# One more landing place for expert weights in the second layer: 4096 arena columns lent to the weight ring for a single load

## The chip, the cores and the metric

The kernel runs on one NeuronCore of a Trainium2 chip. The metric is the device time of one execution in microseconds, lower is better; the time quoted for a kernel is the median of its runs. All data is float32.

## What is computed

The reference is two transformer blocks with latent tokens (256) and context tokens (256), model width 1024. The first block has two layers; each has a mixer (Fourier, global and window attention, gated merge, output projection) and then a mixture of 16 experts. In the second layer only the latent tokens go through the experts, so each expert sees 32 rows:

```
def expert_choice_ffn(h, w_router, w_gate_e, w_up_e, w_down_e):
    cap = CAPACITY_FACTOR * N // N_EXPERTS          # 32 rows per expert
    aff = jax.nn.softmax((h @ w_router), axis=-1)
    top_aff, top_idx = lax.top_k(aff.transpose(0, 2, 1), cap)
    xg = h[bidx, top_idx]
    a = jnp.einsum("becd,edf->becf", xg, w_gate_e)  # 16 experts, 1024 x 1024 each
    u = jnp.einsum("becd,edf->becf", xg, w_up_e)
    out = jnp.einsum("becf,efd->becd", jax.nn.silu(a) * u, w_down_e) * top_aff[..., None]
    return jnp.zeros_like(h).at[bidx, top_idx].add(out)
```

The second block (one layer: gated linear attention, a state space scan, an output projection, a dense feed-forward) follows.

## The kernel before

All weights are read from HBM once, in pieces of 2 MB that fill one slot of 4096 columns on 128 partitions. The slots are the four of `weight_ring` and, in the expert stages only, a fifth one that is cut from the `arena` tile at column 12288. The class `Slots` deals them out in turn; TensorE's program and SyncE's program each run their own copy of it, so that both agree on the slot of every load. `add(r, takes)` lets slot `r` join the turn after so many more loads, `drop(r)` takes it out. `load` (line 1856 onward) makes SyncE wait until the load that had the slot before has been read (`released`), or, for the arena slot's first load, until the arena part itself is free (`extra_free`), and then issues the DMA (L1865). SyncE's queue is in order: a load that waits holds back all that stand behind it.

Stage by stage, for the second layer's experts (`experts(1)`): for each expert, two `gate_up` calls (half 0 and half 1 of the contraction, L1620 in `gate_up_lone`, a gate load and an up load each) and one `down` (L1664, two loads). TensorE's order is `gate_up(0,0)`, `gate_up(0,1)`, then for each expert e: `gate_up(e+1,0)`, `turn_hidden(e)`, `gate_up(e+1,1)`, `down(e)`. SyncE's order is the four loads of expert 0, then for each e the four of expert e+1 and the two `down` loads of e, and after e = 2, 3, 4 and 5 one load each for the second block's context part (`context_piece`). A `gate_up` with half 0 and the first half of a `down` release their slots through the semaphore `half_read`, the others through `fullD`.

The text counts the loads of this stage from 0: loads 0 and 1 are gate and up of expert 0, half 0; 2 and 3 its half 1; 4 and 5 expert 1, half 0; 6 and 7 its half 1; 8 and 9 expert 0's down; 10 and 11 expert 2, half 0; and so on to 98 and 99, the down of expert 15. Loads 0 to 3 use the four ring slots, load 4 the arena slot, and load 5 the slot of load 0. From then on load n waits for the release of load n-5. Loads 100 to 103 are the first four of the second block, which runs with the four ring slots alone.

In the arena, columns 4096 to 8191 hold the merged mixer result `m_sum` until TensorE has turned it (`turn_streams`, L1220), and from `context_piece(1)` on the context part's tiles (`hTc`, `xbc_c`).

Of the kernel before, what the change touches and what calls it, by code (L numbers as in the profile page):

```python
# [29 lines left out]
HD = 64  # L30
EPS = 1e-6
RING = 4
POOL = 4
SLOT = KD * 512
SCALE = HD ** -0.5
# [82 lines left out]
class Slots:  # L118
# [3 lines left out]
    def __init__(self):  # L122
        self.turn, self.taken, self.holder = list(range(RING)), 0, {}
        self.joins = {}

    def take(self):
        if self.taken in self.joins:
            self.turn.insert(0, self.joins.pop(self.taken))
        r = self.turn.pop(0)
        self.turn.append(r)  # L130
        before = self.holder.get(r)
        self.holder[r] = self.taken
        self.taken += 1
        return r, before

    def add(self, r, takes):

        self.joins[self.taken + takes] = r

    def drop(self, r):  # L140
        self.turn.remove(r)
# [6 lines left out]
def build(nc: bass.Bass, A, out):  # L148

    with ExitStack() as ctx:  # L150
# [149 lines left out]
        extra_free = {}  # L300
# [7 lines left out]
            return slice(k, D, KD)  # L308

        def slot(r):  # L310
            return ring[:, r, :] if r < RING else area(12288, SLOT)

        def wide(r):
            return slot(r).rearrange("p (k n) -> p k n", n=D)
# [882 lines left out]
        def _(pe):  # L1197
# [110 lines left out]
            def mixer(l):  # L1308
# [78 lines left out]
                pe.wait_ge(S("m_ready"), due("m_ready"))  # L1387
                turn_streams(m_sum, list(own))
                if l:
                    extra_free[1, RING] = ("m_ready", 2)  # L1390
                pe.wait_ge(S("mT_ready_dve"), due("mT_ready_dve", 4))
                pe.wait_ge(S("mT_ready_act"), due("mT_ready_act", 4))
# [169 lines left out]
            def experts(l):  # L1562
# [220 lines left out]
                late_job = T.n["freeD"]  # L1783
                pair = next_pair(0)
                slots.add(RING, 4 if l else 6)
                pe.wait_ge(S("freeD"), POOL + low_dve)
                pe.wait_ge(S("freeA"), POOL + low_act)
                gate_up(0, 0, pair)
# [58 lines left out]
        @block.sync  # L1847
        def _(sp):
            T = Tally()
            due = T.step  # L1850

            slots = Slots()
            layer = [0]

            def load(*pieces):

                r, before = slots.take()
                if before is not None:
                    signal, jobs = released[before]
                    sp.wait_ge(S(signal), jobs)  # L1860
                elif r >= RING:
                    signal, jobs = extra_free[layer[0], r]
                    sp.wait_ge(S(signal), jobs)
                for dst, src in pieces:
                    sp.dma_start(dst(r), src).then_inc(S(f"slot_landed{r}"), 16)  # L1865

            def load_cols(w, c0, c1):
                wd = c1 - c0
                load((lambda r: slot_view(r)[:, :, 0:wd], big(w, c0, c1)))

            def load_mod_step(cur, turned):
                if cur:
                    w = LAYERS[cur[0]]["w_mod"][:, cur[1] * D:cur[1] * D + D].rearrange("(h k p) n -> h p k n", h=2, p=P)
                    for half in range(2):
                        load((lambda r: wide(r), w[half]))

            def load_outer():

                w = A["w_in_2"][0]
                load((lambda r: slot_view(r)[:, :, 0:272], big(w, B_X + 512, B_END)),  # L1880
                     (lambda r: slot_view(r)[:, :, 288:320], big(w, B_LR, B_Z)))

            for step in EARLY_STEPS:
                load_mod_step(*step)

            sp.wait_ge(S("gate_rows_clear"), 1)
            for l, L in enumerate(LAYERS):
                for g in range(2):
                    for n in range(2):
                        src = L["b_mod"][L["row"], (2 + 3 * g) * D + 512 * n:(2 + 3 * g) * D + 512 * n + 512]  # L1890
                        q = 64 * g + 32 * n
                        sp.dma_start(gate_rows[q:q + 2, l, :], src.partition_broadcast(2)).then_inc(S("gate_bias_landed"), 16)
            for l in range(DEPTH):
                w = A["w_in"][l]
                for u in range(3):
                    load_cols(w, 512 * u, 512 * u + 512)
                    if l == 0 and u == 1:
                        sp.dma_start(const[:, P:], A["const"][:, P:]).then_inc(S("const_landed"), 16)
                if l == 0:
                    for dst, src in small_loads[1]:  # L1900
                        sp.dma_start(dst, src).then_inc(S("smalls_landed_1"), 16)
                for step in LATE_STEPS[l].values():
                    load_mod_step(*step)
                wb = {"w_br_fourier": 2, "w_br_global": 4, "w_br_window": 2}
                for n in range(2):
                    for b, (name, k) in enumerate(wb.items()):
                        load_cols(w, Z_W + b * D + n * 512, Z_W + b * D + n * 512 + 512)
                        wn = A[name][l][:, n * 512:n * 512 + 512]
                        if b == 0:
                            load((lambda r, k=k: slot_view(r)[:, 0:k, :], wn.rearrange("(k p) n -> p k n", p=P)))  # L1910
                        else:
                            load(*((lambda r, k=k, o=o: slot_view(r)[HD * o:HD * o + HD, 0:k, :],
                                    wn[HD * k * o:HD * k * (o + 1), :].rearrange("(k p) n -> p k n", p=HD)) for o in range(2)))
                for n in range(2):
                    load_cols(A["w_out"][l], 512 * n, 512 * n + 512)
                halves = {name: A[name][l].rearrange("e (p h k) n -> e h p k n", h=2, p=P) for name in ("w_gate_e", "w_up_e", "w_down_e")}

                def load_gate_up(e):
                    for half in range(2):
                        for name in ("w_gate_e", "w_up_e"):  # L1920
                            load((lambda r: wide(r), halves[name][e, half]))

                layer[0] = l
                slots.add(RING, 4 if l else 6)
                slots.holder.pop(RING, None)
                load_gate_up(0)
                for e in range(E):
                    if e + 1 < E:
                        load_gate_up(e + 1)
                    for half in range(2):  # L1930
                        load((lambda r: wide(r), halves["w_down_e"][e, half]))
                    if l and e == 2:
                        load_cols(A["w_in_2"][0], B_X, B_X + 512)
                    if l and e == 3:
                        load_outer()
                    if l and e == 4:
                        load_cols(A["w_in_2"][0], B_K, B_K + 256)
                    if l and e == 5:
                        load_cols(A["w_in_2"][0], B_V, B_V + 512)
                slots.drop(RING)  # L1940
            load_block2(sp, load, load_cols, load_outer, T)
# [1130 lines left out]
```

## Time and profile before

| | us |
|---|---|
| median of 3 runs | 2353.37 (2352.24 to 2354.55) |
| the profiled execution, its own time | 2359.08 |
| its span in the trace | 2357.3 |
| TensorE busy | 2051.3 (87%) |
| VectorE busy | 681.4 (29%) |
| ScalarE busy | 415.8 (18%) |
| chain that ended last: TensorE / DMA / VectorE | 70% / 20% / 6% |

The profiled execution lies 1.78 us above its span and 5.7 us above the median, so differences are formed inside the trace and applied to the median. The profile's second part cuts the span in 40 slices of 58.9 us; the second layer's expert stage is slices 24 to 32. Lines such as L1620 are lines of the kernel before; the same statement stands 13 lines further down after the change.

### The profile page before, as it was taken

The numbers are of one execution on the slowest core, as the hardware profiler recorded it, in microseconds if no ns is written. First come the engines' busy times: TensorE is split into PE (matmuls) and PEld (weight loads), VectorE is DVE, ScalarE is ACT, GpSimd is POOL, SyncE is SP. The second block draws the span as 40 slices with busy tenths as digits, with TensorE's granted clock in tenths as the row PEclk, the third lists the DMA queues.
The fourth block names the chain that finished last, engine by engine and source line by source line (L and its number), as shares of the span: only waits on it lengthen the run. The fifth ranks groups of instructions, "written<-read, shape, count | busy, mean of one in ns | idle before, by whom it ended". The sixth has DMA issues, their size and how long they took to land.

```text
span 2357.3 us, 21451 instructions
## 1 busy us (share of the span) xinstructions
PE 2051.3 (87%) x8566; PEld 1011.5 (43%) x8566; DVE 681.4 (29%) x1619; ACT 415.8 (18%) x864; POOL 0.2 (0%) x4
## 2 busy tenths in 40 slices
PE   6989899998888988898899967788776678979998
PEld 3445444444433333333554433343221246748863
DVE  2266210135211212123551142122211148740001
ACT  3045200012200000002151012103100032540000
POOL 0000000000000000000000000000000000000000
PEclk8999899999999999999999978999898888989999
DMA  9129722311499999996285537999999962122432
GB/s 363 72 82 361 263 83 61 116 72 72 198 429 429 429 429 426 429 428 253 96 310 164 199 147 313 419 403 426 429 428 429 430 248 93 51 92 95 166 139 80
DMA packets 111613, 598.14 MB, mean 254 GB/s; under 512 B 9255, under 2 KB 15223, under 8 KB 86811
## 3 DMA queue, kind: packets, MB, share of 16 engines
q1 hardware_dynamic: 107920, 591.82, 62.5%
q10 hardware_dynamic: 3595, 4.95, 0.6%
q8 instruction: 68, 1.11, 0.2%
q14 instruction: 30, 0.25, 0.0%
HBM read 595.71 MB, written 1.05 MB: 253 GB/s over the span
## 4 chain that ended last, share of the span: by engine, by line
PE 70%; DMA 20%; DVE 6%; ACT 2%; issue 2%; DVEq 0%; SPq 0%; ACTq 0%
PE bank L1271 23%; DMA weight_ring<-in_w_up_e 13%; PE bank L1637 10%; PE bank L623 6%; PE bank L1664 4%; PE bank L1620 4%; PE bank L1220 3%; PE bank L642 3%; DMA arena<-in_w_up_e 3%; PE bank L1237 3%; DMA weight_ring<-in_w_down_e 2%; PE bank L1477 2%; PE bank L424 2%; PE bank L1426 2%; DMA weight_ring<-in_w_ada 2%
## 5 line engine op out<-in xcount | busy, mean ns | idle before, releaser
L1271 PE MATMUL bank<-weight_ring,arena 128*128 128x512 f32 (+1 forms) x1328 | 559.8, 584 | 4.4 <-DVE small L2201 1.8
L1271 PEld LDWEIGHTS bank<-weight_ring,arena 128*128 128x128 f32 x1328 | 252.3, 190 | 307.7 <-issue 298.1
L1637 PE MATMUL bank<-weight_ring,arena 128*64 128x512 f32 x832 | 252.3, 645 | 42.2 <-DMA weight_ring<-in_w_up_e 26.1
L1620 PE MATMUL bank<-weight_ring,arena 128*32 128x512 f32 x848 | 160.5, 787 | 82.2 <-DMA weight_ring<-in_w_up_e 62.7
L1664 PE MATMUL bank<-weight_ring,arena 128*64 128x512 f32 (+1 forms) x800 | 180.7, 598 | 11.9 <-DMA weight_ring<-in_w_down_e 7.8
L1220 PE MATMUL bank<-const,arena 128*128 128x128 f32 (+4 forms) x812 | 119.9, 300 | 58.1 <-DVE arena L2102 10.2
L623 PE MATMUL bank<-arena,weight_ring 128*128 128x256 f32 x704 | 152.2, 379 | 0.9 <-DVE small L2249 0.9
L1220 PEld LDWEIGHTS bank<-const,arena 128*128 128x128 f32 (+4 forms) x812 | 104.6, 176 | 111.8 <-issue 69.5
L2976 ACT ACTIVATE arena<-bank 64x512 f32<-64x512 f32 (+1 forms) x64 | 37.7, 590 | 648.5 <-PE bank L1637 410.6
L1637 PEld LDWEIGHTS bank<-weight_ring,arena 128*64 128x64 f32 x832 | 80.4, 148 | 165.3 <-issue 157.2
L623 PEld LDWEIGHTS bank<-arena,weight_ring 128*128 128x128 f32 x704 | 133.7, 190 | 19.3 <-issue 1.1
L2552 DVE TENSOR_TENSOR arena<-bank,arena 32x512 f32<-32x512 f32 x96 | 65.9, 686 | 175.6 <-PE bank L1664 173.4
L1637 PE MATMUL bank<-arena 128*64 128x512 f32 x192 | 98.3, 671 | 16.8 <-DMA weight_ring<-in_w_up_e 16.8
L1620 PEld LDWEIGHTS bank<-weight_ring,arena 128*32 128x32 f32 x848 | 41.8, 139 | 164.4 <-issue 161.4
L1664 PEld LDWEIGHTS bank<-weight_ring,arena 128*64 128x64 f32 (+1 forms) x800 | 54.2, 125 | 132.6 <-issue 111.3
L2537 DVE COPY arena<-bank 128x512 f32<-128x512 f32 (+1 forms) x32 | 17.9, 558 | 297.0 <-PE bank L1220 296.9
L1237 PE MATMUL bank<-weight_ring,silu_c 128*32 128x512 f32 x576 | 74.2, 661 | 14.8 <-DMA weight_ring<-in_w_ada 14.8
L642 PE MATMUL bank<-weight_ring,arena 128*128 128x512 f32 x176 | 75.8, 593 | 1.1 <-DVE arena L997 1.1
L2182 DVE TENSOR_TENSOR arena<-bank,arena 128x512 f32<-128x512 f32 x24 | 16.6, 692 | 192.5 <-PE bank L1271 192.5
L2756 ACT ACTIVATE arena<-bank 128x512 f32<-128x512 f32 x36 | 21.5, 597 | 274.8 <-PE bank L1271 274.8
L2425 DVE TENSOR_TENSOR arena<-bank,arena 32x512 f32<-32x512 f32 x32 | 22.0, 687 | 156.8 <-ACT arena L2976 156.2
L1620 PE MATMUL bank<-arena 128*32 128x512 f32 x176 | 54.4, 774 | 14.7 <-DMA weight_ring<-in_w_up_e 14.7
(383 smaller groups left out, 1819.0 us busy)
## 6 DMA issues: line engine op xcount, KB each, us to landing
weight_ring<-in_w_up_e SPq DMA_DIRECT2D x53, 2048.0 KB, 14.0
weight_ring<-in_w_gate_e SPq DMA_DIRECT2D x52, 2048.0 KB, 16.3
weight_ring<-in_w_down_e SPq DMA_DIRECT2D x50, 2048.0 KB, 14.2
weight_ring<-in_w_in SPq DMA_DIRECT2D x25, 2048.0 KB, 10.2
weight_ring<-in_w_ada SPq DMA_DIRECT2D x24, 2048.0 KB, 12.6
arena<-in_w_down_e SPq DMA_DIRECT2D x14, 2048.0 KB, 14.2
arena<-in_w_gate_e SPq DMA_DIRECT2D x12, 2048.0 KB, 15.7
weight_ring<-in_w_mod SPq DMA_DIRECT2D x12, 2048.0 KB, 9.5
```

The costliest lines, as they stand in the source:

```text
L424: mm = pe.matmul(b[0:m, 0:SEQ], slot_view(r)[:, k, c0:c0 + m], hT[:, k, 0:SEQ], start=(k == 0), stop=(k == KD - 1))
L623: mm = pe.matmul(b[:, n * SEQ:n * SEQ + SEQ], slot_view(r)[:, k, blk * P:blk * P + P], h3T[:, k, :], start=(k == 0), stop=(k == KD - 1))
L642: mm = pe.matmul(bs[t][:, :], ffT[:, k, t * P:t * P + P], slot_view(r)[:, k - k0, :], start=(k == 0), stop=(k == FB - 1))
L1220: return pe.transpose(dst, src, ident[0:src.shape[0], 0:src.shape[0]])
L1237: mm = pe.matmul(b[at:at + 32, :], silu_pad[:, col:col + 32], wide(r)[:, k, n * 512:n * 512 + 512], start=(k == 0), stop=(k == KH - 1))
L1271: mm = pe.matmul(b[:, 0:c1 - c0], lhs[:, k, t * P:t * P + P], slot_view(r)[:, k, c0:c1], start=(k == 0), stop=(k == ks - 1))
L1426: mm = pe.matmul(b[:, :], lhs[:, k, t * P:t * P + P], slot_view(r)[:, k, :], start=(k == 0), stop=(k == KD - 1))
L1477: mm = pe.matmul(b[:, :], xn2[:, t, every8(k)], pick[l][:, t, :], start=(t == 2 * s), stop=(t == 2 * s + 1))
L1620: mm = pe.matmul(b[c:c + R, :], xgT[1][:, KH * half + k, e, :], wide(r)[:, k, n * 512:n * 512 + 512], start=(half == 0 and k == 0), stop=( ...
L1637: mm = pe.matmul(banks_[n][c:c + R, :], xgT[l][:, KH * half + k, e, 0:R], wide(r)[:, k, n * 512:n * 512 + 512], start=(half == 0 and k == ...
L1664: mm = pe.matmul(b[64 * n:64 * n + R, :], hidT[:, KH * half + k, 0:R], wide(r)[:, k, n * 512:n * 512 + 512], start=(half == 0 and k == 0), ...
L2552: dve.tensor_tensor(out_g[rows_, s, n * 512:n * 512 + 512], b[64 * n + CAP * s:64 * n + CAP * s + CAP, :], gate2_b[l][rows_, s, n * 512:n ...
```

## The change

A second borrowed slot, number 5 (`BORROWED`), is cut from the arena at column 4096. `lend` is `add` with a note that the slot isn't put back in turn after its use, so it serves one load. In the second layer it joins after five loads, that is for load 5, the up weights of expert 1, half 0. It is free once TensorE has turned `m_sum` (`fullA` at that count).

```
+BORROWED = RING + 1
+EXTRA_AT = (12288, 4096)
...
+        self.lent = ()
...
         r = self.turn.pop(0)
-        self.turn.append(r)
+        if r not in self.lent:
+            self.turn.append(r)
...
+    def lend(self, r, takes):
+
+        self.lent = (r,)
+        self.add(r, takes)
...
-            return ring[:, r, :] if r < RING else area(12288, SLOT)
+            return ring[:, r, :] if r < RING else area(EXTRA_AT[r - RING], SLOT)
...
+                if l:
+                    extra_free[1, BORROWED] = ("fullA", T.n["freeA"])
...
                 slots.add(RING, 4 if l else 6)
+                if l:
+                    slots.lend(BORROWED, 5)
```

The last two lines stand twice, in TensorE's program and in SyncE's. The amount of work, the order of TensorE's instructions and the order of the loads stay as they are; what changes is the slot of every load from 5 on, and with it what some of them wait for.

SyncE's queue at the start of the stage. Before, loads 2 to 11:

```order
L1865 DMA weight_ring<-in_w_gate_e 128x4096 [waits fullD]
L1865 DMA weight_ring<-in_w_up_e 128x4096 [waits fullD]
L1865 DMA arena<-in_w_gate_e 128x4096 [waits m_ready]
L1865 DMA weight_ring<-in_w_up_e 128x4096 [waits half_read]
L1865 DMA weight_ring<-in_w_gate_e 128x4096 [waits half_read]
L1865 DMA weight_ring<-in_w_up_e 128x4096 [waits fullD]
L1865 DMA weight_ring<-in_w_down_e 128x4096 [waits fullD]
L1865 DMA arena<-in_w_down_e 128x4096 [waits half_read]
L1865 DMA weight_ring<-in_w_gate_e 128x4096 [waits half_read]
L1865 DMA weight_ring<-in_w_up_e 128x4096 [waits fullD]
```

The same loads 2 to 11 after the change (`x2` is two rows alike):

```order
L1878 DMA weight_ring<-in_w_gate_e 128x4096 [waits fullD]
L1878 DMA weight_ring<-in_w_up_e 128x4096 [waits fullD]
L1878 DMA arena<-in_w_gate_e 128x4096 [waits m_ready]
L1878 DMA arena<-in_w_up_e 128x4096 [waits fullA]
L1878 DMA weight_ring<-in_w_gate_e 128x4096 [waits half_read]
L1878 DMA weight_ring<-in_w_up_e 128x4096 [waits half_read]
L1878 DMA weight_ring<-in_w_down_e 128x4096 [waits fullD] x2
L1878 DMA arena<-in_w_gate_e 128x4096 [waits half_read]
L1878 DMA weight_ring<-in_w_up_e 128x4096 [waits fullD]
```

Load 5 goes to the arena and waits for `fullA` in place of the release of load 0. Loads 6 to 10 each wait for the release that stood one load earlier (6 for load 0's, 10 for load 4's). Load 11 waits for load 6's as before, and so do all behind it to load 99; the slots that they land in are other ones.

SyncE's queue at the end of the stage. Before, loads 97 to 103:

```order
L1865 DMA weight_ring<-in_w_down_e 128x4096 [waits half_read] x2
L1865 DMA arena<-in_w_down_e 128x4096 [waits fullD]
L1865 DMA weight_ring<-in_w_in 128x8x272 [waits fullD]
L1865 DMA weight_ring<-in_w_in 128x8x32
L1865 DMA weight_ring<-in_w_in 128x8x512 [waits half_read]
L1865 DMA weight_ring<-in_w_in 128x8x512 [waits fullD]
L1865 DMA weight_ring<-in_w_in 128x8x512 [waits half_read]
```

After:

```order
L1878 DMA weight_ring<-in_w_down_e 128x4096 [waits half_read] x2
L1878 DMA weight_ring<-in_w_down_e 128x4096 [waits fullD]
L1878 DMA weight_ring<-in_w_in 128x8x272 [waits half_read]
L1878 DMA weight_ring<-in_w_in 128x8x32
L1878 DMA weight_ring<-in_w_in 128x8x512 [waits fullD]
L1878 DMA weight_ring<-in_w_in 128x8x512 [waits half_read]
L1878 DMA weight_ring<-in_w_in 128x8x512 [waits fullD]
```

The arena slot's last use is now load 95 and not load 99, so that the four ring slots are held by loads 96 to 99 and not 95 to 98: each of loads 100 to 103 waits for a release that comes one later.

## Rows read from the trace of the kernel before

**Rows 1.** The page, second part: DMA share in tenths and GB/s by slice

```profile
DMA  9129722311499999996285537999999962122432
GB/s 363 72 82 361 263 83 61 116 72 72 198 429 429 429 429 426 429 428 253 96 310 164 199 147 313 419 403 426 429 428 429 430 248 93 51 92 95 166 139 80
```

**Rows 2.** SyncE's DMA issues in order: start us, us, queue, line, transfer

```profile
1388.57 0.33 SPq L1865 DMA_DIRECT2D weight_ring<-in_w_gate_e  x1
1388.94 0.43 SPq L1865 DMA_DIRECT2D weight_ring<-in_w_up_e  x1
1389.41 0.43 SPq L1865 DMA_DIRECT2D arena<-in_w_gate_e  x1
1427.94 0.33 SPq L1865 DMA_DIRECT2D weight_ring<-in_w_up_e  x1
1428.32 0.42 SPq L1865 DMA_DIRECT2D weight_ring<-in_w_gate_e  x1
1438.02 0.33 SPq L1865 DMA_DIRECT2D weight_ring<-in_w_up_e  x1
1438.39 0.43 SPq L1865 DMA_DIRECT2D weight_ring<-in_w_down_e  x1
1441.45 0.33 SPq L1865 DMA_DIRECT2D arena<-in_w_down_e  x1
...
1453.73 0.33 SPq L1865 DMA_DIRECT2D weight_ring<-in_w_up_e  x1
```

**Rows 3.** Windows: stretch, its us, engines busy, TensorE clock, DMA share, GB/s

```profile
1409.00:1428.00 19.00, 15.13 (x55) 7.71 (x55) 7.17 (x13) 1.55 (x2) 0.00 (x0) 0.77 0.01 1
1428.00:1430.00 2.00, 2.00 (x5) 1.54 (x6) 0.00 (x0) 0.00 (x0) 0.00 (x0) 1.00 0.58 139
1429.00:1440.00 11.00, 10.90 (x75) 5.82 (x77) 0.81 (x1) 4.64 (x7) 0.00 (x0) 1.00 1.00 393
1440.00:1887.00 447.00, 335.83 (x1796) 128.11 (x1790) 83.22 (x188) 61.47 (x110) 0.00 (x0) 0.87 1.00 423
```

**Rows 4.** TensorE in order of time, with the idle time ahead in brackets

```profile
1356.53 3.48 PE L1220 MATMUL bank<-const,arena 128*128 128x128 f32 x16 [2.25 <-DVE small L2194]
1434.33 3.64 PE L1620 MATMUL bank<-weight_ring,arena 128*32 128x512 f32 x32
1442.21 1.04 PE L1220 MATMUL bank<-const,arena 32*128 32x32 f32 x8 [0.81 <-DVE arena L2425]
1448.31 5.37 PE L1620 MATMUL bank<-weight_ring,arena 128*32 128x512 f32 x32 [5.06 <-DMA weight_ring<-in_w_up_e]
1453.49 3.62 PE L1664 MATMUL bank<-weight_ring,arena 128*32 128x512 f32 x16
```

**Rows 5.** The chain that ended last: start us, us, what

```profile
1438.02 10.15 DMA weight_ring<-in_w_up_e
...
1771.46 21.10 DMA weight_ring<-in_w_up_e
...
1862.24 19.27 DMA weight_ring<-in_w_up_e
```

**Rows 6.** TensorE's waits from 1438 to 1905 us: us, times, longest

```profile
PE bank L1620 <- DMA weight_ring<-in_w_up_e: 77.4, 20, 6.3
PE bank L1620 <- DMA arena<-in_w_up_e: 19.4, 4, 6.2
```

**Rows 7.** TensorE in order of time, the end of the stage

```profile
1891.34 3.63 PE L1664 MATMUL bank<-weight_ring,arena 128*32 128x512 f32 x16 [0.93 <-DMA weight_ring<-in_w_down_e]
1894.90 1.06 PE L1220 MATMUL bank<-const,arena 32*128 32x32 f32 x8
1897.13 3.63 PE L1664 MATMUL bank<-weight_ring,arena 128*32 128x512 f32 x16 [1.17 <-DVE arena L2537]
1901.15 3.63 PE L1664 MATMUL bank<-arena 128*32 128x512 f32 x16 [0.40 <-DMA arena<-in_w_down_e]
1906.48 3.70 PE L1601 MATMUL bank<-arena 128*128 128x512 f32 x8 [1.71 <-DVE small L2556]
...
1921.70 13.01 PE L424 MATMUL bank<-arena,weight_ring 128*64 128x256 f32 x48 [0.76 <-DVE small L2249]
```

**Rows 8.** DMA issues from 1885 to 1900 us: KB each, us to landing

```profile
weight_ring<-in_w_in SPq DMA_DIRECT2D x1, 128.0 KB, 16.6
```

**Rows 9.** Windows, columns as in rows 3

```profile
1444.00:1446.00 2.00, 0.00 (x0) 0.00 (x0) 0.00 (x0) 0.00 (x0) 0.00 (x0) 0.76 1.01 426
1550.00:1560.00 10.00, 10.00 (x52) 3.19 (x45) 2.81 (x5) 1.18 (x2) 0.00 (x0) 0.96 0.91 316
```

More of the change, by code:

```diff
@@ L1924, in _ @@
                 slots.add(RING, 4 if l else 6)
+                if l:
+                    slots.lend(BORROWED, 5)
                 slots.holder.pop(RING, None)
```

## The prediction, made before the changed kernel was timed

> **What bounds the kernel now.** I read the page's slices first, because the change touches one stage only. In the second layer's expert stage the DMA row shows nines and 426 to 430 GB/s for most of it [rows 1]; the grouped window from 1440 to 1887 us says the same in one row, share 1.00 and 423 GB/s, while TensorE is busy 336 of 447 us [rows 3]. Then the waits: TensorE stops 24 times for an up load, 96.8 us in all (77.4 + 19.4), none longer than 6.3 us [rows 6]. And the chain that ended last goes from an issue through 19 to 21 us of DMA to the next gate_up [rows 5]. So this stage ends when its bytes have come through, and TensorE follows. Two questions remain: when does the stream start, and does it ever pause?
>
> It pauses just ahead of the stage. Loads 2, 3 and 4 are issued at 1388.57 to 1389.41, and the next, load 5, only at 1427.94, when gate_up(0,0) has released its ring slot [rows 2]. Three loads keep the engines busy until about 1404 (1389.4 and three times the 4.94 us found below); from 1409 to 1428 us they stand at share 0.01 [rows 3]. That is some 24 us in which nothing is fetched, ahead of 447 us that are bound by fetching.
>
> **What one load costs there.** Two rows of the chain give it: the up load issued at 1771.46 lands 21.10 us later, at 1792.56, the one issued at 1862.24 lands at 1881.51 [rows 5]. Between them lie three experts of six loads: 88.95 / 18 = 4.94 us per load. The grouped window agrees: 2.097 MB / 423 GB/s = 4.96 us [rows 3].
>
> **The change, part by part.**
>
> Load 5 moves into the gap. Its new wait is for TensorE's turning of m_sum, which is over at 1356.53 + 3.48 = 1360.0 [rows 4], long before SyncE comes to it. So it is issued right behind load 4, at about 1389.9, and is moved between 1404 and 1409, where the engines stand still now. Its own cost is nothing; the cover is 24 us wide and it needs 5. Nothing queued behind it on SyncE is held: the next load couldn't go before 1427.9 anyway.
>
> At 1427.94 the stream starts again, now with loads 6 and 7 instead of 5 and 6. From here the stream has one load less to carry: -4.94 us at its end, if it never runs dry. I follow it through the first turns. Loads 8 and 9 go at 1438.02 (the release of loads 2 and 3), load 10 at 1441.4 (load 4), all three as their predecessors do now [rows 2]. The restart's own delay (139 GB/s in the first two us, then 393 [rows 3]) is paid in both kernels.
>
> On TensorE the wait ahead of gate_up(1,1) goes. Today it ends at 1448.31 after 5.06 us, for load 7, issued at 1438.02 and landed 10.15 us later [rows 4, 5]. After the change load 7 is issued at 1428.3, and loads 6 and 7 have been moved by about 1440; turn_hidden is over at 1443.25, so gate_up(1,1) starts there, 5.06 us earlier. It takes 3.64 us if the clock holds and 5.37 as today if not [rows 4], so it ends between 1446.9 and 1448.6. What is late next is load 8 for down(0): issued at 1438.02 as load 7 is today, it should land at 1448.17. So down(0) starts near 1448.5, where it now starts at 1453.49: 4.9 to 5.3 us earlier. The removed wait is partly replaced by up to 1.3 us ahead of down(0), and the net is still one load.
>
> Does the stream stay fed? Now: loads 5 and 6, 4.2 MB, are through at about 1439.5 (393 GB/s over the 11 us to 1440 make 4.3 MB [rows 3]), loads 7 to 10 last until 1459.3 (four by 4.94), and load 11 is issued at 1453.73 [rows 2], 5.5 us before. After: loads 8 to 10 last until 1454.3, and load 11 is issued when gate_up(1,1) ends, at 1446.9 to 1448.6, again 5.7 to 7.4 us before. From load 11 on every load waits for the release of the load five before it, as now, and both sides (releases and stream) stand 4.9 to 5.1 us earlier. So I carry the whole 4.94 us through the stage.
>
> The end of the stage: the last ups are waited for, the second half of down(14) waits 0.93 us, the first half of down(15) waits 1.17 us for VectorE, its second half 0.40 us for load 99 [rows 7]. All of it hangs on the loads and on TensorE's own earlier steps and moves with them. Load 99 is now followed at once by load 100; afterwards load 100 comes one release later, so load 99 has less beside it and the 0.40 us may go too. Bounds for this term: 0 to 0.4 us gained; I take 0.
>
> Loads 100 to 103 each wait one release longer, at most one half of down, 3.63 us [rows 7]. The one needed first is load 100. Its second transfer (128 KB) is issued at about 1887.8 and lands 16.6 us later [rows 8], at 1904.4, and TensorE starts on it at 1921.70 [rows 7]: a slack of 17.3 us against 3.6. Cost zero. Other slots for the loads in between: same sizes, same number of partitions, cost zero.
>
> **Sum.** -4.94 + 0 + 0 = -4.9 us, with -4.5 to -5.4 from the bounds of 0 to 0.4 us at the end, the 5.06 us at TensorE, and about as much for the unevenness of single loads. In the trace 2357.3 becomes 2352.4; on the median 2353.37 becomes 2348.4.
>
> **A rate from the notes.** The trace shows 423 to 429 GB/s for the whole stage [rows 1, 3]. The Trainium skill (DMA: Bandwidth & Descriptors, section Bandwidth) says of loads from HBM that the side of the HBM binds, at about 358 GB/s per core when both cores of a domain stream. By that rule a load would take 5.9 us and the gain would be 5.9; the trace disagrees with it for this core, which streams alone.
>
> **Rivals.**
>
> 1. *The stream pauses where it doesn't now.* With three loads instead of four queued at 1441, a late release shows. If load 7, second of its pair, landed only at 1448 and gate_up(1,1) ended at 1453.7 as today, load 11 would come 0.6 us before the queue is empty, and with about 1.3 us from issue to first bytes (half of the first two us at 1427.94 are empty [rows 3]) 0.7 us are lost. The stage has one more such thin place, 0.91 share from 1550 to 1560 us [rows 9], worth another 0.3 to 0.9 us if it grows by its own size. For it: only three loads in the queue. Against it: the slack worked out above. Gain 3.9 us: 2349.5.
>
> 2. *A load is worth more than the steady rate says* (5.9 us: 2347.5). For it: the first pair after the pause takes 11.6 us from 1427.94 to 1439.5, 5.8 us each. Against it: the pair that restarts afterwards pays that too.
>
> 3. *Nothing comes of it*: the loads are paced by releases, and not by the stream, or load 5 isn't issued early. Against it: share 1.00. 2353.4.
>
> 4. *Slower: the tail falls to the low clock.* TensorE's granted clock falls while it waits for load 7 (0.76 from 1444 to 1446, nothing running [rows 9]), and the gate_up behind it takes 5.37 us instead of 3.64 [rows 4]. Today the last down and the scatter behind it run at full clock (3.63, 3.63 and 3.70 us [rows 7]). The shift gives TensorE another pattern of waits; if it met the tail at 1.2 GHz, these three would take twice as long, +10.96 us, net +6.0: 2359.4. It decides once a wait like the one of 5.06 us at 1448 stands between the last gate_up and down(15). Against it: the idle spells there are 0.93, 1.17 and 0.40 us, and nothing lengthens them. The Trainium skill (TensorE: Matmul & The Clock Gate, section HAM oscillation) says of kernels with short bursts between DMA waits that every burst may start cold; the trace agrees at 1448, and by that rule the tail would be hit only if a DMA wait of that length moved into it.
>
> **How the numbers follow.** Forecast 0.76, rival 1 0.14, rival 2 0.04, rival 3 0.03, rival 4 0.03. The time is the forecast's, 2348.4. About 0.2%, 4.7 us, is what a measurement here can tell from no change, and the forecast of 4.9 lies just beyond it: of its 0.76 I count 0.55 as faster by over 0.2% and 0.21 as within. With rival 2 that makes 0.59 faster; with rivals 1 and 3 0.38 the same; 0.03 slower. The range takes in rival 2 and most of rival 1, with a little for the runs' own spread: 2346.9 to 2350.4.
>
> **What would show it.** In the changed kernel's trace: an up load into the arena issued near 1389.9; DMA busy until about 1409; the 5.06 us wait ahead of gate_up(1,1) gone and at most 1.3 us ahead of down(0); load 11 issued near 1447 to 1449; share 1.00 through the stage; the scatter behind down(15) at about 1901.5 instead of 1906.48, and the last block moved by the same 4.9 us with no new wait for a DMA. I am wrong if the share of DMA dips after 1454, if the shift shrinks from expert to expert, or if the shift at 1906 isn't there any more at the end.

## The result

| | median, us | runs |
|---|---|---|
| before | 2352.80 (2349.24 to 2355.44) | 6 |
| changed | 2344.52 (2343.43 to 2350.11) | 6 |

The ratio is 0.9972 with an interval from 0.9960 to 0.9984: faster by 0.28%, some 6.6 us, with 3.8 to 9.4 allowed by the interval. The ratio isn't the quotient of the two medians, which lie 8.28 us apart. The direction is as forecast, and the gain lies just beyond 0.2%, though the interval reaches down to 0.16%. The time isn't as forecast: 2344.52 lies below the range of 2346.9 to 2350.4.

The profiled executions differ by 9.0 us of span (2357.3 and 2348.3). The slices of the changed kernel's page, DMA share in tenths and GB/s:

```profile
DMA  9129621311499999996275546999999962122432
GB/s 362 74 94 361 253 87 56 116 72 72 197 429 429 429 428 427 428 428 254 112 283 192 170 203 279 416 419 425 429 428 430 428 258 103 41 99 94 164 137 80
```

They are the slices of [rows 1] but for the stretch ahead of the stage and the start of it. SyncE's issues there (start us, us, queue, line, transfer):

```profile
1390.60 0.43 SPq L1878 DMA_DIRECT2D arena<-in_w_gate_e  x1
1391.07 0.46 SPq L1878 DMA_DIRECT2D arena<-in_w_up_e  x1
1429.15 0.33 SPq L1878 DMA_DIRECT2D weight_ring<-in_w_gate_e  x1
1429.53 0.43 SPq L1878 DMA_DIRECT2D weight_ring<-in_w_up_e  x1
1439.24 0.80 SPq L1878 DMA_DIRECT2D weight_ring<-in_w_down_e  x2
1442.67 0.33 SPq L1878 DMA_DIRECT2D arena<-in_w_gate_e  x1
1448.10 0.33 SPq L1878 DMA_DIRECT2D weight_ring<-in_w_up_e  x1
```

Load 5 (the second line) goes out 0.47 us behind load 4, ahead of the pause, and the pairs behind it go with the same releases as in [rows 2] (this execution reached the stage 1.2 us later than the one of before). The windows of the same stretch (columns as in rows 3):

```profile
1404.00:1406.00 2.00, 0.72 (x4) 0.33 (x6) 0.58 (x4) 0.40 (x2) 0.00 (x0) 0.50 1.07 459
...
1410.00:1429.00 19.00, 15.04 (x54) 7.73 (x54) 7.25 (x13) 1.55 (x2) 0.00 (x0) 0.76 0.04 15
...
1440.00:1442.00 2.00, 2.00 (x25) 0.63 (x16) 0.12 (x1) 1.75 (x3) 0.00 (x0) 1.00 0.89 303
1442.00:1887.00 445.00, 330.12 (x1814) 126.16 (x1808) 84.50 (x191) 63.50 (x113) 0.00 (x0) 0.90 1.01 425
```

The DMA engines are busy at 1404 to 1406 now, where load 5 is moved, stand still from about 1410, and are full again for the whole stage. TensorE at the start of the stage and at its end, with the idle time ahead of each piece in brackets:

```profile
1443.43 1.04 PE L1229 MATMUL bank<-const,arena 32*128 32x32 f32 x8 [0.81 <-DVE arena L2440]
1444.40 3.64 PE L1631 MATMUL bank<-weight_ring,arena 128*32 128x512 f32 x32
1447.86 3.61 PE L1675 MATMUL bank<-weight_ring,arena 128*32 128x512 f32 x16
1453.25 3.63 PE L1675 MATMUL bank<-weight_ring,arena 128*32 128x512 f32 x16 [1.78 <-DMA weight_ring<-in_w_down_e]
...
1884.57 3.63 PE L1675 MATMUL bank<-weight_ring,arena 128*32 128x512 f32 x16 [1.17 <-DMA weight_ring<-in_w_down_e]
1888.13 1.06 PE L1229 MATMUL bank<-const,arena 32*128 32x32 f32 x8
1890.36 3.63 PE L1675 MATMUL bank<-weight_ring,arena 128*32 128x512 f32 x16 [1.17 <-DVE arena L2552]
1894.41 3.63 PE L1675 MATMUL bank<-weight_ring,arena 128*32 128x512 f32 x16 [0.42 <-DMA weight_ring<-in_w_down_e]
1899.74 3.70 PE L1612 MATMUL bank<-arena 128*128 128x512 f32 x8 [1.71 <-DVE small L2571]
```

The wait of 5.06 us ahead of gate_up(1,1) [rows 4] is gone, the burst runs at 3.64 us, and a wait of 1.78 us stands ahead of the second half of down(0). The end of the stage looks as in [rows 7], with the same small waits, 6.74 us earlier on the clock of the trace; measured from the start of gate_up(0,0), which is 1.22 us later here, it is 7.96 us earlier. Another 2.27 us come in the last block: the burst that takes 13.01 us at 1921.70 [rows 7] takes 10.74 here.

```profile
1914.95 10.74 PE L433 MATMUL bank<-arena,weight_ring 128*64 128x256 f32 x48 [0.82 <-DVE small L2264]
```

So the spans differ by 7.96 + 2.27 - 1.22 = 9.0 us: 4.94 that were forecast and 4.1 that were not. Are these the change's or chance?

### The profile page after: what moved, and what is told of

Same layout as the page of the kernel before. It is cut to its first block, busy times and chain, and to the rows that moved or that the text cites. A ratio compares the mean times of both kernels' runs of the same rounds, so it can differ in the third digit from the quotient of the medians.

```text
span 2348.3 us, 21451 instructions
## 1 busy us (share of the span) xinstructions
PE 2038.8 (87%) x8566; PEld 1007.4 (43%) x8566; DVE 681.3 (29%) x1619; ACT 415.5 (18%) x864; POOL 0.2 (0%) x4
## 4 chain that ended last, share of the span: by engine, by line
PE 71%; DMA 19%; DVE 6%; ACT 2%; issue 2%; DVEq 0%; SPq 0%; ACTq 0%
PE bank L1280 24%; DMA weight_ring<-in_w_up_e 12%; PE bank L1648 10%; PE bank L632 6%; PE bank L1675 4%; PE bank L1229 3%; PE bank L651 3%; PE bank L1631 3%; DMA weight_ring<-in_w_down_e 3%; PE bank L1246 3%; DMA arena<-in_w_up_e 2%; PE bank L1488 2%; PE bank L433 2%; PE bank L1437 2%; DMA weight_ring<-in_w_ada 1%
## 5 line engine op out<-in xcount | busy, mean ns | idle before, releaser
L1631 PE MATMUL bank<-weight_ring,arena 128*32 128x512 f32 x816 | 145.0, 744 | 68.5 <-DMA weight_ring<-in_w_up_e 55.5
L1675 PE MATMUL bank<-weight_ring,arena 128*64 128x512 f32 (+1 forms) x816 | 184.9, 599 | 22.0 <-DMA weight_ring<-in_w_down_e 17.9
L632 PEld LDWEIGHTS bank<-arena,weight_ring 128*128 128x128 f32 x704 | 134.0, 190 | 18.9 <-issue 1.1
L2552 DVE COPY arena<-bank 128x512 f32<-128x512 f32 (+1 forms) x32 | 17.9, 558 | 296.5 <-PE bank L1229 296.4
```

The costliest lines, as they stand in the source:

```text
L632: mm = pe.matmul(b[:, n * SEQ:n * SEQ + SEQ], slot_view(r)[:, k, blk * P:blk * P + P], h3T[:, k, :], start=(k == 0), stop=(k == KD - 1))
L1631: mm = pe.matmul(b[c:c + R, :], xgT[1][:, KH * half + k, e, :], wide(r)[:, k, n * 512:n * 512 + 512], start=(half == 0 and k == 0), stop=( ...
L1675: mm = pe.matmul(b[64 * n:64 * n + R, :], hidT[:, KH * half + k, 0:R], wide(r)[:, k, n * 512:n * 512 + 512], start=(half == 0 and k == 0), ...
```

## The experiments

Two yardsticks are used. The ratio has an interval of about 0.1%, 2.4 us, either way. The stage, from the start of gate_up(0,0) to the scatter behind the last down, is read from each trace, and leaves out what happens before and behind: 1906.48 - 1424.24 = 482.24 us in the trace of before, 474.28 in that of the changed kernel. "gate_up(1,1)" below is its start, measured from that of gate_up(0,0). What the stage leaves out is large: gate_up(0,0) starts anywhere from 1416.2 to 1425.9 us in the 14 traces of this study, so much of the runs' spread arises ahead of the place where this change acts.

### The kernel before, again

No edit.

> The kernel before once more, unchanged, for a second trace. From the start of gate_up(0,0) to the scatter behind the last down the first trace of before has 1906.48 - 1424.24 = 482.24 us and the trace of the changed kernel 1899.74 - 1425.46 = 474.28, 7.96 us less, where one load is worth 4.94. Theory A (one load's time, and the other 3 us are scatter of a single trace): this second trace has a stage of 479 to 481 us, some us shorter than the first. Theory B (3 us more come from the change itself, by another queue or other slots): it has 482 to 483 us again. Ratio to before 1.000 by both.

Measured: ratio 1.0000 (0.9991 to 1.0009), stage 478.89 us, 3.35 less than in the first trace of the same program; gate_up(1,1) at 22.2 us and not 24.1. That is just below theory A's 479 to 481 and far from theory B's: the first trace of before had drawn a long stage. The 35 runs of before in this comparison run from 2344.08 to 2359.37 us, where the three that the forecast knew spread over 2.3.

Where it lost its time can be seen. From 12 us ahead of gate_up(4,0) to 40 us behind it, the columns as in rows 3, in the first trace of before, in this one, and in the changed kernel:

```profile
1525.97:1577.97 52.00, 45.36 (x252) 25.79 (x255) 9.12 (x22) 4.93 (x13) 0.00 (x0) 0.93 0.98 404
```

```profile
1522.82:1574.82 52.00, 44.31 (x256) 25.62 (x259) 9.12 (x22) 4.93 (x13) 0.00 (x0) 0.98 1.02 423
```

```profile
1521.26:1573.26 52.00, 43.99 (x256) 25.67 (x259) 9.12 (x22) 4.92 (x13) 0.00 (x0) 0.96 1.02 422
```

The dip of [rows 9] to 316 GB/s is not in the other two. In the first trace it costs (422 - 404) GB/s for 52 us, 0.94 MB or 2.2 us of the stream. gate_up(4,1) took 6.47 us there, 5.33 in one of the other thirteen traces and 3.64 in twelve; whether that burst made the dip wasn't tested.

The burst behind the stage varies for itself as well. In this trace of before it takes 12.94 us, with no DMA wait ahead of it:

```profile
1916.19 12.94 PE L424 MATMUL bank<-arena,weight_ring 128*64 128x256 f32 x48 [0.76 <-DVE small L2249]
```

### The changed kernel, again

No edit.

> The changed kernel once more, for a second trace and a narrower ratio. Theory A (one load, 4.94 us): ratio 0.9979, the stage 475 to 477 us. Theory B (one load and 2 to 3 us that the change brings beside it): ratio 0.9968 or less, the stage 474 to 475 us again.

Measured: 2347.90 us, ratio 0.9979 (0.9968 to 0.9990), stage 474.17 us. The ratio is theory A's to the digit, the stage theory B's. Against the second trace of before the stage is 4.7 us shorter.

### The sixth place without the fetch in the pause

```
                     signal, jobs = extra_free[layer[0], r]
+                    if r == BORROWED:
+                        signal, jobs = released[slots.taken - 6]
                     sp.wait_ge(S(signal), jobs)
```

> The changed kernel, but load 5, though it goes to the lent place, waits for the release of load 0 as before, so that it is issued near 1428 us together with loads 6 and 7: the sixth place without the fetch in the pause. If the gain is the fetch in the pause (the forecast's mechanism): 0 +- 0.5 us, stage as before. If it is the deeper queue after the restart (no dry moment at 1440 and no late releases): 1 to 3 us faster, and then this is what came on top of the 4.94.

Measured: 2351.62 us, ratio 1.0001 (0.9988 to 1.0014), stage 478.24 us, gate_up(1,1) at 20.7 us. In this measurement the gain is gone when the fetch isn't in the pause, and the stage is 4.0 us longer than the changed kernel's; a second one, below, gives a ratio of 0.9981. What the deeper queue does is seen in one place. The window 8 to 14 us behind the first issue of the restart, in the kernel before:

```profile
1435.94:1441.94 6.00, 5.46 (x52) 1.73 (x44) 1.25 (x2) 2.46 (x3) 0.00 (x0) 1.00 1.00 374
```

in the changed kernel:

```profile
1437.15:1443.15 6.00, 5.47 (x52) 1.74 (x44) 1.24 (x2) 2.46 (x3) 0.00 (x0) 1.00 0.97 388
```

and here, where loads 5, 6 and 7 go together at the restart:

```profile
1435.28:1441.28 6.00, 5.47 (x52) 1.73 (x44) 1.24 (x2) 2.46 (x3) 0.00 (x0) 1.00 1.01 434
```

With two loads queued the rate dips when they run out at 1440; with three it doesn't. That is (434 - 374) GB/s for 6 us, 0.36 MB or 0.8 us of the stream. The changed kernel has two queued at that moment, as before, so it keeps the dip. The other traces agree: 371 to 388 GB/s in the eight others with two loads queued, 437 and 434 in the two others with three pieces.

### The fetch in the pause without the deeper queue behind it

```
+                late = range(stage[0] + 6, stage[0] + 11) if stage else ()
                 if before is not None:
-                    signal, jobs = released[before]
+                    signal, jobs = released[before + (slots.taken - 1 in late)]
                     sp.wait_ge(S(signal), jobs)
...
                     slots.lend(BORROWED, 5)
+                    stage.append(slots.taken)
```

> The changed kernel, but loads 6 to 10 each wait for the release that they waited for before (one later): the fetch in the pause without the deeper queue behind it. At the restart load 6 goes with one release, 7 and 8 with the next at 1438. If only the bytes count and the queue doesn't run dry: -4.9 us as the changed kernel. If the queue at the restart counts: load 6 alone is moved by 1434, the engines stand still until loads 7 and 8 come at 1438 to 1439.5, so 4 to 5 us are given back and nearly nothing is left of the gain (0 to -1 us).

Measured: 2352.10 us, ratio 0.9999 (0.9989 to 1.0009), stage 478.76 us. The issues and the windows of 6 us from the restart:

```profile
1385.35 0.51 SPq L1880 DMA_DIRECT2D arena<-in_w_up_e  x1
1423.42 0.33 SPq L1880 DMA_DIRECT2D weight_ring<-in_w_gate_e  x1
1433.51 0.33 SPq L1880 DMA_DIRECT2D weight_ring<-in_w_up_e  x1
```

```profile
1423.42:1429.42 6.00, 6.00 (x19) 4.44 (x20) 0.81 (x1) 1.25 (x2) 0.00 (x0) 1.00 0.87 330
1429.42:1435.42 6.00, 5.90 (x56) 2.15 (x58) 0.00 (x0) 3.34 (x5) 0.00 (x0) 1.00 0.25 63
1435.42:1441.42 6.00, 2.76 (x28) 1.48 (x24) 1.92 (x5) 0.61 (x2) 0.00 (x0) 0.92 1.00 423
```

Load 5 is fetched early here too, and nearly nothing comes of it in time, as expected by the second branch: load 6 alone is through after 6 us, and at 63 GB/s, share 0.25, the engines stand nearly still for some 4.5 us until the next release. The early fetch opens a hole of nearly its own size behind it. It pays only since the lent place also frees load 0's ring slot for load 6, so that two loads stand ready at the restart.

### The waits at the end of the stage alone

The kernel before, with `released[before + 1]` for loads 100 to 103.

```
+                late.extend(range(slots.taken, slots.taken + 4))
                 load_block2(...)
...
-                    signal, jobs = released[before]
+                    signal, jobs = released[before + (slots.taken - 1 in late)]
```

> The kernel before, with one part of the change: loads 100 to 103 each wait one release longer, as they do after it. The forecast's step (17.3 us of slack at load 100 against 3.6): ratio 1.000, the last load of the stage and the rest of the kernel unmoved within 0.4 us. Rival (this later issue clears the way for load 99 or delays the last block): the time from the scatter to the end, 450.8 and 450.7 us in the two traces of before, 448.6 in both of the changed kernel, comes down to 448.6; or it grows by up to 3.6.

Measured: ratio 1.0003 (0.9993 to 1.0013), stage 480.85 us: no effect on the time that can be seen, as forecast. The time behind the scatter was 448.60 us, the rival's figure. In the 14 traces of this study it falls near 448.4 (7) or near 450.7 (6), once 445.4, and with it the burst of 48 takes 10.74 or 12.9 us; a trace of the unchanged kernel before had 448.39 as well, so this part needs no edit to appear.

The same holds for another thing that this trace shows: the first half of down(15) took 5.32 us in place of 3.63, at the low clock. The fourth trace of the unchanged kernel before, below, has it too:

```profile
1892.94 5.32 PE L1664 MATMUL bank<-weight_ring,arena 128*32 128x512 f32 x16 [1.16 <-DVE arena L2537]
```

From the start of gate_up(15,0) to the scatter takes 35.7 us in these two traces and in that of the lent place used twice, and 34.5 to 34.6 in the other eleven: 1.1 us for the clock.

### One load taken out in the middle of the stage

The kernel before; expert 8's second down load is cut to 64 columns.

```
+                        if l and e == 8 and half:
+                            load((lambda r: wide(r)[:, :, 0:64], halves["w_down_e"][e, half][:, :, 0:64]))
+                        else:
                             load((lambda r: wide(r), halves["w_down_e"][e, half]))
```

> The kernel before, but the second down load of expert 8 moves 64 of its 1024 columns only, so 15/16 of one load are left out in the middle of the stage (that expert's result is not computed from its weights). It prices one load in the stream by itself. Stream-bound stage: 15/16 of 4.94 = 4.6 us less, stage 274.2 to 274.6 us under 482.2 and 478.9 of the two traces of before minus 4.6, that is near 474.3 to 477.6; ratio 0.998. If the stage were paced by releases or by TensorE: no gain.

(The figures to read there are 474.3 to 477.6; the pair ahead of them is a slip.) Measured: 2348.31 us, ratio 0.9990 (0.9979 to 1.0002), stage 475.62 us. The ratio's interval holds both the 0.998 that was expected and no gain. Inside its own trace, from expert 9's second gate_up to expert 12's, it takes 85.2 us where the thirteen other traces have 87.9 to 89.2, 88.3 on average: 3.1 us, not 4.6. The windows point to a reason (this kernel's trace):

```profile
1711.00:1717.00 6.00, 6.00 (x26) 1.50 (x27) 2.53 (x4) 0.00 (x0) 0.00 (x0) 1.00 1.02 431
```

TensorE is busy without a break there (a scatter, two downs, a context piece and a gate_up in a row), so nothing is released sooner, and I take it that the stream meets its five full places: from 1725 to 1730 its share is 0.84, where the second trace of before has 1.00. By this reading a load is worth its 4.9 us only where TensorE still waits for the stream. This run prices a load in that place; it doesn't confirm the forecast's 4.94 for the start.

### The lent place used twice

The changed kernel; the place is put back in turn once (`self.left` starts at 2) and serves load 11 as well, which goes out at 1436.78, 17.9 us behind the start of gate_up(0,0), and not 22.6 us behind it as in the changed kernel.

```
+        elif self.left > 1:
+            self.left -= 1
+            self.turn.append(r)
```

> The changed kernel, but the lent place is put back in turn once and serves load 11 too, so that loads 11 to 16 also go one release earlier: a deeper queue for longer, with no byte more in the pause. If the stream is fed well enough after the restart (the forecast: load 11 comes 5 to 7 us before the queue is empty): as the changed kernel, ratio 0.998, stage 474 to 475 us. If late releases still cost something: 1 to 2 us better, stage 472 to 473.

Measured: 2343.84 us, ratio 0.9970 (0.9960 to 0.9981), stage 474.70 us. The ratio lies inside the changed kernel's intervals and the stage is no shorter than its 474.1 to 474.3. But this trace holds the 1.1 us of down(15) at the low clock. At the start of gate_up(15,0) it stands at 439.0 us, the changed kernel's three traces at 439.5 to 439.7: once the stream runs, a deeper queue brings at most some 0.6 us, and not the 1 to 2 that late releases would have cost.

### Half of load 5 in the pause

The changed kernel; load 5 goes as two transfers of 1 MB, the second with load 0's release, and TensorE waits for both.

```
+                if r == BORROWED:
+                    (dst, src), = pieces
+                    for k in range(2):
+                        if k:
+                            signal, jobs = released[slots.taken - 6]
+                            sp.wait_ge(S(signal), jobs)
+                        h = slice(2 * k, 2 * k + 2)
+                        sp.dma_start(dst(r)[:, h, :], src[:, h, :]).then_inc(S(f"slot_landed{r}"), 16)
+                    return
```

> The changed kernel, but only the first half of load 5 (1 MB) is moved in the pause; its second half waits for the release of load 0 and goes near 1428 us ahead of loads 6 and 7. If the gain is the bytes that are moved in the pause, half of it is left: stage 476.3 to 476.7 us (between 474.2 with the whole load and 478.2 to 478.9 with none), ratio 0.999. If it is all or nothing (TensorE's wait at gate_up(1,1)): 474 or 478.5.

Measured: 2349.16 us, ratio 1.0001 (0.9992 to 1.0010), stage 475.64 us. The time says no gain, its interval just short of the expected 0.999; the trace says half or a little more. gate_up(2,0) starts 37.2 to 37.6 us after gate_up(0,0) in the traces of the changed kernel and of the lent place used twice, 39.2 here, and 41.6 and 41.7 with the sixth place alone. gate_up(15,0) starts at 439.5 to 439.7 in the changed kernel, at 441.1 here, at 443.5 and 443.6 with the sixth place alone. So the dose is seen in one trace, through the whole stage. In the runs' time it isn't seen, and why stays open.

### Two more traces of before, and the pair once more

> The kernel before once more, for its trace alone. So far the stage (start of gate_up(0,0) to the scatter behind the last down) is 482.2, 478.9 and, with the tail's waits alone changed, 480.9 us; with the sixth place but no fetch in the pause 478.2; with the change 474.3 and 474.2. If the change brings one load's time and nothing else, the kernels without a fetch in the pause have one mean and this is a draw from 478 to 482. If the sixth place adds something of its own at the restart, this one lies above 479 and gate_up(1,1) starts 21.8 us or more after gate_up(0,0), where the run with the sixth place alone had 20.7.

> As the run before it: one more trace of the kernel before. By the one theory a stage of 478 to 482 us with no floor; by the other above 479, gate_up(1,1) 21.8 us or more after gate_up(0,0).

> The sixth place without the fetch in the pause, again. If bytes alone count: ratio 1.000 and a stage within 478 to 482 us. If the deeper queue at the restart is worth 1 to 2 us beside the bytes: ratio 0.9993 to 0.9996, stage 478 to 479 us again and gate_up(1,1) 20.7 us after gate_up(0,0) again.

> The changed kernel a third time. One load's time alone: ratio 0.9979 as in the second measurement. One load and 1 to 2 us more: 0.9972 as in the first. The stage 474.0 to 474.6 us either way, as in both traces so far.

Measured: the third and fourth traces of before have stages of 479.16 and 481.19 us and gate_up(1,1) at 23.1 and 23.0, so both meet what the sixth place's own effect asks for, the third narrowly. The sixth place alone: 2349.34 us, ratio 0.9981 (0.9969 to 0.9993), stage 478.00, gate_up(1,1) at 20.6; the stage is as the second theory had it, and the ratio is lower than either theory's. Its profiled run reached gate_up(0,0) at 1416.2 us, 7.4 us sooner than the first trace of the same program, so part of such a ratio can arise ahead of the stage. The changed kernel: 2344.43 us, ratio 0.9969 (0.9958 to 0.9980), stage 474.05; that is nearer to one load and something more than to one load alone.

The fourth trace of before has a smaller loss at the place where the first has its dip, again from 12 us ahead of gate_up(4,0) to 40 us behind it:

```profile
1524.69:1576.69 52.00, 45.00 (x260) 25.88 (x262) 9.12 (x22) 4.93 (x13) 0.00 (x0) 0.96 1.01 413
```

That is 0.47 MB under the changed kernel's 422 GB/s, 1.1 us of the stream. The twelve traces without such a loss have 420 to 423 GB/s.

All stages together, in us:

| kernel | stages | gate_up(1,1) |
|---|---|---|
| before | 482.2, 478.9, 479.2, 481.2 (mean 480.4) | 24.1, 22.2, 23.1, 23.0 |
| sixth place, no fetch in the pause | 478.2, 478.0 | 20.7, 20.6 |
| fetch in the pause, later releases | 478.8 | 21.4 |
| the waits at the end alone | 480.9 | 22.4 |
| half of the load in the pause | 475.6 | 18.9 |
| lent place used twice | 474.7 | 18.9 |
| changed | 474.3, 474.2, 474.1 | 18.9, 19.0, 18.9 |

The stage of the changed kernel is 6.2 us shorter than the mean of before. Of that, 4.0 us come with the fetch in the pause, and 2.2 lie between before and the place alone. Of the 2.2, 1.3 come from two of the four traces of before, whose stages lie 3.2 and 2.2 us above those of the other two. Most of that can be seen: the first lost 2.2 us at the dip, the fourth 1.1 there and 1.1 at down(15). The second and third lost neither; their 478.9 and 479.2 lie 0.9 us above the place alone, about what its fuller restart is worth, and 4.9 above the changed kernel, which is one load's time. This split was made with the traces at hand, after the runs; nothing was forecast from it and tested.

The runs agree with the 4.0. Two comparisons hold both kernels: the place alone has a mean of 2352.2 and 2349.0 us, the changed kernel 2347.8 and 2345.3, 4.4 and 3.7 us less. Against before, the place alone stands at 1.0001 and 0.9981, 2.1 us on average with 0 to 4 allowed, so what it is worth by itself isn't settled.

## Why the prediction was right or wrong

**What bounds the stage, and the pause ahead of it: right.** The engines stay full with and without the change, but for the dip of [rows 9], and most of the gain hangs on the 2 MB moved at 1404 to 1409: with the same slots and the fetch back at 1428 the stage grew by 4.0 us and the runs' mean by 4.4 and 3.7. Half the bytes left about half of the shift in the one trace, though not in the runs' time.

**Load 5 issued at about 1389.9: right**, 0.47 us behind load 4, nothing held that could have gone earlier.

**TensorE's wait and its successor: right in kind.** gate_up(1,1) started as soon as turn_hidden was over. down(0) itself had no wait and started 6.9 us earlier, not 4.9 to 5.3; the new wait stood one half down later than I said (1.78 us for load 9 and none for load 8), within 0.5 us of the 1.3 that I gave.

**The stream stays fed: right**, share 1.01 from 1442 to 1887 us; the deeper queue of the run that used the place twice added at most 0.6 us. Rival 1 didn't come, and the thin place that it feared would grow is not seen in the changed kernel at all: from 12 us ahead of gate_up(4,0) to 40 us behind it its three traces have 421 and 422 GB/s. That the point mattered is shown by the run with later releases, where the stream paused and took the whole gain.

**The end of the stage: right.** Tested alone, 1.0003; the 0.40 us wait is still there (0.42).

**Rival 2 (2347.5) came nearer in size than the forecast, but not by its mechanism.** It had a load cost more at the restart. The fetch by itself measured 4.0 us, not 5.9, and the restart's dip is in both kernels.

**Rival 4's clock was mispriced and its condition is wrong.** None of the changed kernel's three traces has the low clock in down(15). Two traces of kernels without the early fetch have it, and one with the lent place used twice, so it needs no shift. It came with no wait over 1.2 us between gate_up(15,1) and down(15), where the rival asked for one of about 5. It reached the first half of down(15) alone and cost 1.1 us, not 10.96.

**The step that failed is the size of the sum's one term**, in the prediction's words "So I carry the whole 4.94 us through the stage", with the bounds of 4.5 to 5.4 and "a little for the runs' own spread" around it. Three comparisons give 0.9972, 0.9979 and 0.9969, in us 6.6, 4.9 and 7.3; together that is 6.3, with 4.7 to 7.8 allowed (my estimate from the three intervals). The means of the runs in these comparisons, 28 of the changed kernel (2346.4) and 63 of before (2353.1), differ by 6.7 us, good to 1.3. (A fourth comparison didn't hold the changed kernel, and its 32 runs of before have a mean of 2350.6, 2.5 us lower, so they are left out.) The stages in the traces differ by 6.2.

The term priced the bytes and took the stage of before to lose nothing else. The price of the bytes fits: the two traces of before without such a loss lie 4.9 us above the changed kernel. What the term lacks is what the other two lose beside the bytes, 2.2 us in the first trace, whose dip the prediction had in front of it [rows 9] and used for a rival only, and 2.2 in the fourth (1.1 at the dip, 1.1 for the clock at down(15)). The three traces of the changed kernel lose neither. Whether the change removes these losses, or three traces missed them by luck, stays open: the six traces of the edited kernels that don't have the whole change (the place alone twice, the later releases, the waits at the end, the cut load, the half load) have no such dip either.

The clock is a rival for the rest that no run settles. Over whole runs the mean granted clock of TensorE is 0.935 to 0.936 in the changed kernel, 0.933 and 0.935 with the place alone and 0.929 to 0.930 in before, and the burst behind the stage is one place where a higher clock is worth 2.2 us. In the traces the change goes with a higher clock in the stage as well (0.89 to 0.91 against 0.87 to 0.88 in its first 470 us), where TensorE mostly waits for loads and the clock costs little.

**The distance to the range, 2348.4 against 2344.52, has three parts:** 0.6 us because before was 2352.80 and not 2353.37, 1.7 because the ratio gave 6.6 and not 4.9, and 1.7 because the medians drew 8.28 where the ratio gave 6.6. The last part I take for the draw of two medians of six, so for luck; the second is the term above. I took the spread from three runs (2.3 us) and from one trace, and built a range of 3.5 us on it. Before runs over 15 us, and a median of six is uncertain by 1.2 to 1.5 us (my estimate from a spread of 2.9 to 3.3 us), so that a true 2346 or 2347 can well be read as 2344.5. The base moves too: before was 2353.55 in one comparison, 2350.04 in another.

**The rate from the notes.** By the 358 GB/s that the Trainium skill (DMA: Bandwidth & Descriptors, section Bandwidth) gives a core when both of its HBM domain stream, a load would take 5.9 us, an estimate from that rate, and the runs allow such a gain. That isn't evidence that the rate binds here: the stream ran at 425 GB/s in the changed kernel too.

## What to carry to other kernels

When a stage is bound by its stream of weights, look for idle DMA time ahead of it: each load moved there is worth one load's time at the end, provided that the slots behind it are also free a step earlier, else the hole moves to behind the early load. Check afterwards where TensorE sets the pace; there a load may be worth less. Before you price a change of 0.2%, look at several traces of the kernel before and not at one: what one of them loses beside the mechanism may not be in the next. And size the range from many runs, not from three.

## What was not expected

A stage bound by DMA still varied by 3.3 us between traces of the same program, by a dip of the stream in two of four and by the clock at down(15) in one. And the first burst of the last block took either 10.74 or about 12.9 us, behind the same waits; TensorE's granted clock during it was 0.70 in the first trace of before and 0.92 in that of the changed kernel:

```profile
1919.00:1931.00 12.00, 11.24 (x42) 7.74 (x41) 4.75 (x11) 4.23 (x9) 0.00 (x0) 0.70 0.01 4
```

```profile
1912.00:1924.00 12.00, 11.18 (x52) 8.77 (x51) 6.29 (x15) 6.43 (x12) 0.00 (x0) 0.92 0.05 16
```

All three traces of the changed kernel and both of the sixth place alone had the short burst, two of six of the kernels before (the four of before, and those with the tail's waits and the cut load); it was short in the run that used the place twice, and long in the two whose fetch was early without the deeper queue or early by half. So it goes neither with the early fetch nor with its absence; whether the change has a part in it stays open.
